# Issuing the second store of the residual X from SyncE instead of ScalarE

**Profiler page.** The page is one execution under the profiler, slowest core; times in us unless marked ns, Lnnn a source line. Parts: engine busy times, 40 slices in busy tenths (PEclk is TensorE's granted clock), DMA queues, the critical chain, the costliest instruction groups (busy, mean ns, idle before and its releaser), DMA issues.

```text
span 1226.0 us, 22114 instructions
## 1 busy us (share of the span) xinstructions
PE 1189.7 (97%) x8466; PEld 1124.9 (92%) x8466; DVE 929.6 (76%) x1398; ACT 638.8 (52%) x1250; POOL 94.3 (8%) x124
## 2 busy tenths in 40 slices
PE   8999999999999999999998999999999999999997
PEld 6999999999989799999965678979999999999986
DVE  7998999999988835534257452178988999899986
ACT  6665655565555423232266243345665655565565
POOL 2000000000000004504034000200000000000000
PEclk9999999999999999999999699999999999999999
DMA  8224223323332322323200100332143233223232
GB/s 258 76 66 136 81 90 107 104 66 108 104 121 89 92 69 69 81 65 89 68 14 18 31 1 19 86 112 70 52 121 104 71 103 104 86 87 104 87 129 78
DMA packets 162550, 104.72 MB, mean 85 GB/s; under 512 B 16908, under 2 KB 160353, under 8 KB 161937
## 3 DMA queue, kind: packets, MB, share of 16 engines
q1 hardware_dynamic: 161200, 99.14, 27.9%
q0 software_dynamic: 1088, 1.84, 0.5%
q10 hardware_dynamic: 160, 2.36, 0.5%
HBM read 95.06 MB, written 8.27 MB: 84 GB/s over the span
## 4 chain that ended last, share of the span: by engine, by line
PE 86%; DVE 7%; ACT 2%; issue 2%; DMA 2%; SPq 0%; DVEq 0%; ACTq 0%
PE PS L638 52%; PE PS L391 17%; PE PS L680 4%; PE PS L2272 2%; PE PS L2243 2%; PE PS L409 2%; PE PS L2258 1%; DMA RAWP<-in_ff_w_up 1%; PE PS L1966 1%; PE PS L423 1%; PE PS L1618 1%; ACT WQ_HI L739 1%; DMA XIN<-in_x_prompt 1%; DVE SB L786 1%; PE PS L436 1%
## 5 line engine op out<-in xcount | busy, mean ns | idle before, releaser
L638 PE MATMUL PS<-HHI,WQ_HI 128*128 128x288 f32 x1120 | 331.4, 296 | 0.0
L638 PE MATMUL PS<-HLO,WQ_HI 128*128 128x288 f32 x1120 | 330.4, 295 | 0.0
L638 PE MATMUL PS<-HHI,WQ_LO 128*128 128x288 f32 x1120 | 329.4, 294 | 0.0
L739 ACT ACTIVATE WQ_HI<-SB 128x512 fp32r<-128x512 f32 (+2 forms) x288 | 164.0, 571 | 103.3 <-DVE SB L786 51.4
L638 PEld LDWEIGHTS PS<-HHI,WQ_LO 128*128 128x128 f32 x1120 | 210.9, 188 | 0.0
L638 PEld LDWEIGHTS PS<-HLO,WQ_HI 128*128 128x128 f32 x1120 | 210.3, 188 | 0.0
L638 PEld LDWEIGHTS PS<-HHI,WQ_HI 128*128 128x128 f32 x1120 | 209.9, 187 | 0.2 <-issue 0.2
L638 PE MATMUL PS<-UHI,WQ_HI 128*128 128x288 f32 x616 | 185.1, 300 | 8.2 <-DVE ULO L852 2.9
L638 PE MATMUL PS<-ULO,WQ_HI 128*128 128x288 f32 x616 | 182.9, 297 | 0.0
L638 PE MATMUL PS<-UHI,WQ_LO 128*128 128x288 f32 x616 | 182.7, 297 | 0.0
L739 ACT ACTIVATE WQ_HI<-RAWP 128x512 fp32r<-128x512 f32 (+2 forms) x216 | 121.7, 563 | 32.2 <-PE PS L638 23.6
(11 more groups left out here) (383 smaller groups left out, 2165.0 us busy)
## 6 DMA issues: line engine op xcount, KB each, us to landing
RAWP<-in_ff_w_gate SPq DMA_DIRECT2D x44, 512.0 KB, 3.9
RAWP<-in_ff_w_up SPq DMA_DIRECT2D x44, 512.0 KB, 5.2
RAWP<-in_ff_w_down SPq DMA_DIRECT2D x24, 768.0 KB, 4.4
RAW<-in_w_in SPq DMA_DIRECT2D x21, 512.0 KB, 3.7
XOLD<-x_spill SPq DMA_DIRECT2D x2, 2304.0 KB, 9.5
RAWP<-in_ff_w_down SPq DMA_DIRECT2D x8, 512.0 KB, 3.4
RAW<-in_w_out SPq DMA_DIRECT2D x8, 512.0 KB, 3.9
x_spill<-X SPq DMA_DIRECT2D x1, 2304.0 KB, 9.8
```

The costliest lines, as they stand in the source:

```text
L638: last = nc.tensor.matmul(PS[:, bank, 0:HT], w, h, start=i in (P1, P7, P2) and k == 0 and s == 0, stop=k == n - 1 and s == 2, skip_group_c ...
L739: nc.scalar.activation(wide(WQ_HI[:, i], n), src, ACT.Copy).then_inc(f["w_hi"].sem, 1)
```

**Old kernel.**

| | before |
|---|---|
| time, median of 3 | 1227.36 us (1218.93 to 1228.06) |
| the profiled execution's own time | 1228.06 us |
| its span in the profile | 1226.0 us |
| mean granted TensorE clock | 0.987 |
| PE busy | 1189.7 us (97%) |
| DVE busy | 929.6 us (76%) |
| ACT busy | 638.8 us (52%) |
| DMA, HBM read and written | 95.06 and 8.27 MB |

**Task.**

```python
def swiglu_half(x, pre_g, w_gate, w_up, w_down, post_g):
    h = rms_norm(x, pre_g)
    u = jax.nn.silu(h @ w_gate) * (h @ w_up)
    return x + 0.5 * rms_norm(u @ w_down, post_g)

def run_layer(x, pos, token_mix, ff1, mix, ff2):
    x = swiglu_half(x, *ff1)
    ...
    x = x + rms_norm(merged @ w_out, mix_post_g)
    x = swiglu_half(x, *ff2)
    return x, new_state
```

**Modification.** The store of X in the second feed-forward block is taken out of ScalarE's program and put into SyncE's. There it stands behind the loads of job 1 and ahead of those of job 2, the place that the first block's store has already. The waits for the eight parts of X go with it.

```diff
@@ -2420,7 +2420,7 @@
             start_sp(sp)
             ffn_sp(sp, ff[0], a["ff1_w_gate"][0], a["ff1_w_up"][0], a["ff1_w_down"][0], lambda: spill_sp(sp, ff[0], None))
             load_mix(sp)
-            ffn_sp(sp, ff[1], a["ff2_w_gate"][0], a["ff2_w_up"][0], a["ff2_w_down"][0], lambda: None)
+            ffn_sp(sp, ff[1], a["ff2_w_gate"][0], a["ff2_w_up"][0], a["ff2_w_down"][0], lambda: spill_sp(sp, ff[1], post))
             finish_sp(sp)
 
         @block.gpsimd
@@ -2445,7 +2445,6 @@
             plain_high(act, ff[1], 1, 0)
             post_act(act, post)
             squares_act(act, fpre[1], post)
-            spill_sp(act, ff[1], post)
             pre_root_act(act, fpre[1])
             ffn_act(act, ff[1], fpre[1], fpost[1])
             fpost_act(act, ff[1], fpost[1])
```

**Forecast.** Between the feed-forward blocks a chain of small steps was taken to set the time, with TensorE the bound before it. 1227.4 us plus 8.8 for the reciprocal plus 8 for the clock gave 1244 us, range 1234 to 1251 (8 chances in 10).

**After the run.** Slower: a run takes 1.0% more time than it did.

| | before | changed |
|---|---|---|
| time, median | 1218.93 us (8 runs, 1216.52 to 1228.06) | 1231.36 us (8 runs, 1228.07 to 1238.90) |
| ratio to before, 95% interval | | 1.010 (1.0075 to 1.0127) |
| span of the profiled execution | 1226.0 us | 1228.5 us |
| X complete | 815.85 us | 809.13 us |
| reciprocal of the pre-norm starts | 819.90 us | 823.60 us |

What follows compares the result with a forecast made beforehand.

Steps and rivals of the forecast that it cites:

- holds those loads back until X is complete: SyncE's queue before the second feed-forward block: job 2's loads, issued at about 798.2 and 798.57, must wait until about 816.2 us.
- taking the issue off ScalarE saves nothing: Second block's pre-norm: store issued at 816.18 us, but the next root waits for TensorE's sums until 819.46; saving nothing.
- the late reciprocal: Pre-norm between the feed-forward blocks: reciprocal starts at 828.7 instead of 819.9 us, behind job 2's weight sums, 8.8 us late.
- The pair of loads: Job 2's weights behind the store: store lands at 823.1 us, 3 us of pure transfer follow, giving 826.
- expected to idle for some 7 us: TensorE between the two feed-forward blocks: would stand idle for some 7 us.
- nothing behind gives the time back: Plain jobs after the stretch: TensorE is busy throughout, so none of the 8.8 us is recovered.
- the low clock: TensorE after the idle time: clock mostly at 1.2 GHz, part of it falling into the idle time, counted as 8 us.
- The sign: Whole kernel: slower by over 1%, chance 0.77; within 1% 0.21; faster by over 1% 0.02.
- The start of the sum: Whole kernel's time before the change, taken as 1227.4 us.

**Why the prediction missed, though it named the cause.**

The main cause of the loss is an order, not a transfer. The store, put ahead of job 2's weight loads in SyncE's program, holds those loads back until X is complete. They used to go out some 17 us ahead of that (the second at 798.57 us, with X complete at 815.85). VectorE needs them for three sums that stand ahead of the pre-norm's reciprocal, and so the reciprocal came 14.47 us after X instead of 4.05. The prediction said this, and the runs showed both halves of it: with the store one job later the kernel took 1220.24 us against 1219.89 of the kernel before, and with the store where the change puts it but the sums behind the normed input 1220.26 us.

It said that taking the issue off ScalarE saves nothing. That held: ScalarE's root waited 2.89 us for TensorE's sums with the issue and without it.

It gave the late reciprocal 8.8 us; it was 10.4 us (14.47 - 4.05). The pair of loads was counted as landing 9.8 us after the store's issue, by adding 3 us of transfer to the store's 6.9 us. Store and loads together needed 11.75 us (809.24 to 820.99): beside the loads the store took 8.3 us instead of 6.9, and the second load landed 3.4 us after the store's landing (809.24 + 8.3 = 817.5). TensorE, expected to idle for some 7 us, idled for 10.47 us. It also said that nothing behind gives the time back; in the profile 0.9 us of the loss was made up by about 910 us.

It gave the low clock 8 us: "Here part of the low stretch would fall into the idle time, so I count 8 us." This is the step that failed; it was about 1.2 us. The clock fell to 1.2 GHz as forecast, at about 817.4 us, but it was back at 2.4 GHz at 828 us, and TensorE had no work before 823.84 us. Only ten small products and some fillers ran slowly: reciprocal to first product took 5.54 us against 4.36. With 15 more calls of filler products put into the gap, which kept the clock at full speed, 1.1 us came back and 10.5 us stayed. The estimate had been carried over from a low stretch of some 20 us in the token mixer of one execution, in which TensorE was busy nearly throughout (23.51 of 24 us); here TensorE was idle for most of the low stretch. The length isn't a constant either: the same 24 us window had a mean clock of 0.57 in that execution and of 0.79 in the changed kernel's.

The forecast loss was therefore 16.8 us, and 11.6 us were measured in the stretch, 12.4 us between the medians. The sign came out as forecast. Whether the loss is over 1% stays open: the ratio is 1.010, and its interval, from 1.0075 to 1.0127, holds 1.01.

The start of the sum was high too, by 8.4 us, and in the forecast time this weighed as much as the clock term. 1227.36 us was the median of three executions, two of them near 1228 us; with five more it was 1218.93 us. The profiled execution of 1228.06 us was one of the two, and more low clock outside the stretch in question put its X 6.7 us later than in the changed kernel's profile. The forecast of 1244 us was 12.8 us too high: 8.4 us for the start and 6.8 us for the clock, less 1.6 us for the reciprocal and 0.8 us by which the medians differ more than the stretch. With the right start it would have been 1218.93 + 16.8 = 1235.7 us, still 4.4 us above the measured time.

The Trainium skill, on the page "TensorE: Matmul & The Clock Gate", section "Loop structure matters more than you think", has it that TensorE goes cold when it waits for a DMA. The trace agrees on the fall (a mean clock of 0.51 in the idle stretch). What the fall cost was set by how much work lay in the low stretch: 5.54 us instead of 4.36.

**What to carry to other kernels.**

A DMA that waits for late data must not be issued ahead of loads that could go early, since an issuer that works in order makes everything behind it wait for that data too; with the store one place further back the same move was free (1220.24 us against 1219.89). Ask then which engine consumes the held-back load, and what stands behind that consumer in its own order: here it was an operation of 0.2 us, on which TensorE's next work hung, and letting it go first made the late loads free (1220.26 us). When a low clock is to be priced, count the work that will run in it, not the time that it lasts.

**What the runs showed of the hardware.**

A shorter idle time cost more to the low clock than a longer one. After 10.47 us of idling in the changed kernel it took 5.54 us from the reciprocal to the first product, 1.2 us more than before. So it did after 10.39 us, with the loads waiting for X and the store on ScalarE. After 4.68 us, with the wait for X, then the loads, then the store, it took 6.28 us, 1.9 us more: there the low stretch (from about 816.6 to 823.4 us) lay on the work, which began at 816.96 us, and not in the gap. Each of these is one profiled execution.

The total of one and the same kernel goes with the granted clock. Of the changed kernel's executions the one of 1228.07 us had a mean clock of 0.992 and the one of 1238.90 us 0.981; no other cause was looked for.

The issue of the second of two loads right behind the store kept SyncE busy for 3.26 us, against 0.57 us without a store ahead of it. It didn't matter here, as SyncE had nothing else to do, but it was the same in every run with store and loads in this order (3.25 to 3.28 us in four runs), and it was gone with the store on ScalarE (0.57 us).

A separate queue gave the loads no protection: beside a store of 2304 KB started at the same moment from ScalarE they landed in 10.0 and 11.2 us, and with the store 1.2 us behind them in the same queue in 4.0 and 5.5 us. Whether it was the lead alone, or the common queue too, that kept them clear of the store was not tested: no run gave loads in a queue of their own such a lead.
